# Down-weight high parts moved ahead of the result evictions in a mixture-of-experts decoder step

## The diff under test

ScalarE makes the four slices of the next down weights directly after the block's last down product, then the two evictions, then it waits for these and issues the store. Before, the evictions came first and the store was issued between D0 and D1. VectorE's order stays as it was. At the end of an iteration, `own.restart()` (a wait for the engine's own counter, which this loop does not use, and its clearing) is left out on both engines.

```diff
 # VectorE, one_block
                     split(e + 1, "D1")
                 if more:
                     b_hid(dve.snap(n + 1), 0)
-                own.restart()
...
 # ScalarE, one_block
                 act.wait_ge(s("down_done"), n)
+                if more and splits:
+                    split(e + 1, "D0")
+                    split(e + 1, "D1")
                 act.wait_ge(s("y_stored"), act.snap(16 * n))
                 A.activation(yb[:, 0:BANK], bank[6][:, :], ACT.Copy).then_inc(s("bank6_free"), 1)
                 if more:
                     A.activation(yb[:, BANK:], bank[7][:, :], ACT.Copy).then_inc(s("bank7_free"), 1)
-                if more and splits:
-                    split(e + 1, "D0")
                 act.wait_ge(s("bank6_free"), act.snap(n + 1))
                 act.wait_ge(s("bank7_free"), act.snap(n + 1))
                 act.dma_start(y_rows[bass.ds(b * P, P), :], yb).then_inc(s("y_stored"), 16)
-                if more and splits:
-                    split(e + 1, "D1")
                 if more:
                     b_silu(act.snap(n + 1), 0)
                 else:
                     for k in range(KC // 2, KC):
                         final_pg(0, k)
-                own.restart()
```

## The program it belongs to

```python
y = jnp.zeros_like(t)
for e in range(N_EXPERTS):
    hid = jax.nn.silu(t @ w_gate[e]) * (t @ w_up[e])      # 1024 -> 512
    y = y + comb[:, e:e + 1] * (hid @ w_down[e])          # 512 -> 1024
```

## The kernel as it stood

| what | before |
|---|---|
| median of 3 runs | 1089.42 us (1087.49 to 1089.66) |
| the profiled execution | 1084.62 us, span 1082.9 us |
| busy share: PE, DVE, ACT | 95%, 63%, 48% |
| PE's weight load waiting for the product `sg` of VectorE, 500 to 930 us | 19.9 us in 25 waits |
| blocks (evictions of bank 6, 521 to 944 us) | 24 |

### Profiler output for the unedited kernel

The page is one execution under the profiler, slowest core; times in us unless marked ns, Lnnn a source line. Parts: engine busy times, 40 slices in busy tenths (PEclk is TensorE's granted clock), DMA queues, the critical chain, the costliest instruction groups (busy, mean ns, idle before and its releaser), DMA issues.

```text
span 1082.9 us, 15206 instructions
## 1 busy us (share of the span) xinstructions
PE 1031.5 (95%) x5065; PEld 837.8 (77%) x5066; DVE 682.1 (63%) x1098; ACT 517.0 (48%) x907; POOL 194.9 (18%) x336
## 2 busy tenths in 40 slices
PE   6999999999899999997999999999999999988996
PEld 5877699987667788875877888777788888866884
DVE  4422466740967765467599477999945753577764
ACT  6733322031312121256688467898845662463332
POOL 2711001100012221311001000100000000076641
PEclk9999999999999999997999999999999999998999
DMA  8994320210623362446599676999957744253531
GB/s 343 277 285 74 104 80 1 79 63 20 198 73 121 94 243 92 146 152 245 182 384 380 245 291 223 385 363 402 375 214 293 273 175 166 76 192 121 180 108 44
DMA packets 72247, 210.06 MB, mean 194 GB/s; under 512 B 10895, under 2 KB 36111, under 8 KB 59274
## 3 DMA queue, kind: packets, MB, share of 16 engines
q1 hardware_dynamic: 62090, 175.07, 45.4%
q0 software_dynamic: 6512, 21.77, 6.0%
q10 hardware_dynamic: 3600, 12.62, 2.9%
HBM read 170.79 MB, written 38.65 MB: 193 GB/s over the span
## 4 chain that ended last, share of the span: by engine, by line
PE 71%; DVE 11%; ACT 8%; issue 5%; DMA 2%; DVEq 1%; POOL 1%; ACTq 0%; another core or an unknown queue 0%; POOLq 0%; SPq 0%
PE bank L639 10%; PE bank L641 10%; PE bank L640 9%; ACT w_hi L2044 5%; PE bank L633 4%; PE bank L664 4%; PE bank L666 4%; PE bank L665 4%; PE bank L735 3%; PE bank L736 3%; PE bank L737 3%; PE bank L886 2%; PE bank L888 2%; PE bank L887 2%; DVE w_lo L1609 2%
## 5 line engine op out<-in xcount | busy, mean ns | idle before, releaser
L1609 DVE SCALAR_TENSOR_TENSOR w_lo<-raw_gu,cols,w_hi 128x512 fp32r<-128x512 f32 x256 | 173.7, 746 | 7.0 <-issue 3.1
L2044 ACT ACTIVATE w_hi<-raw_gu,cols 128x512 fp32r<-128x512 f32 x256 | 161.9, 713 | 9.6 <-issue 9.6
L639 PE MATMUL bank<-w_hi,xh 128*128 128x512 f32 x384 | 152.6, 397 | 2.0 <-DVE xl L1115 2.0
L641 PE MATMUL bank<-w_hi,xl 128*128 128x512 f32 x384 | 150.4, 392 | 0.0
L640 PE MATMUL bank<-w_lo,xh 128*128 128x512 f32 x384 | 150.2, 391 | 0.0
L639 PEld LDWEIGHTS bank<-w_hi,xh 128*128 128x128 f32 x384 | 72.6, 189 | 16.7 <-issue 2.4
L641 PEld LDWEIGHTS bank<-w_hi,xl 128*128 128x128 f32 x384 | 72.5, 189 | 15.6
L640 PEld LDWEIGHTS bank<-w_lo,xh 128*128 128x128 f32 x384 | 72.6, 189 | 14.4
L1115 DVE TENSOR_TENSOR w_lo<-raw_d,w_hi 128x1024 fp32r<-128x1024 f32 x64 | 74.1, 1220 | 12.2 <-ACT w_hi L2047 12.2
L639 PE MATMUL bank<-w_hi,hid_hi 128*128 128x512 f32 x192 | 79.0, 412 | 0.0
L1649 DVE TENSOR_TENSOR sg<-bank,sg 128x256 f32<-128x256 f32 x48 | 20.1, 419 | 92.5 <-ACT sg L2062 92.5
(11 more groups left out here) (390 smaller groups left out, 2172.8 us busy)
## 6 DMA issues: line engine op xcount, KB each, us to landing
raw_gu<-in_w_gate_up SPq DMA_DIRECT2D x64, 1024.0 KB, 6.9
raw_d<-in_w_down_rows SPq DMA_DIRECT2D x32, 1024.0 KB, 7.3
y_rows<-yb ACTq DMA_DIRECT2D x24, 512.0 KB, 5.5
raw_w<-in_w_in_blocks SPq DMA_DIRECT2D x20, 512.0 KB, 6.9
y_rows<-ones SPq DMA_DIRECT2D x16, 512.0 KB, 6.6
xr<-in_x_prompt_t SPq DMA_DIRECT2D x8, 512.0 KB, 9.4
xst<-in_x_prompt SPq DMA_DIRECT2D x8, 512.0 KB, 10.2
raw_o<-in_w_out SPq DMA_DIRECT2D x8, 512.0 KB, 3.4
```

The source lines that it names most:

```text
L639: nc.tensor.matmul(out, lh(k), rh(k), start=(k == 0), stop=False)
L641: last = nc.tensor.matmul(out, ll(k), rh(k), start=False, stop=(k == (K or len(ks)) - 1))
L1609: ins = V.scalar_tensor_tensor(out=gu_lo[:, k, half, :], in0=raw_gu[half][:, k, :], scalar=gain(e, k), in1=gu_hi[:, k, half, :].bitcast(F3 ...
L2044: ins = A.activation(gu_hi[:, k, half, :], raw_gu[half][:, k, :], ACT.Copy, scale=gain(e, k))
```

## A guess before measuring

TensorE was taken to bound several-block experts, the weight split one-block experts. A 4.5 us loss in nine one-block experts, less 1.8 us at six other handovers and the small counter-wait gain, gave +2.6 us: 1092.0 us, range 1085 to 1096.5.

## Timing with the edit

New time over old: 1.0143, so slower.

The changed kernel took 1102.53 us in the median of four runs (1097.99 to 1105.6), the kernel before 1088.45 us beside it: ratio 1.0143, 95% interval 1.0108 to 1.0178. It is slower by 1.1 to 1.4%, and both medians lie above the range that was forecast.

What follows compares the result with a forecast made beforehand.

Steps and rivals of the forecast that it cites:

- The wait at the store: ScalarE's sequencer stands at the store until the evictions end, nothing queued behind; SiLU at 674.7 instead of 673.72 us.
- A one-block expert loses about 0.5 us: At handovers into one-block experts, VectorE's A0 starts at about 676.85 instead of 676.38 us; nine lose 4.5 us.
- the bookkeeping was taken as a fixed time: Between SiLU and ScalarE's A0: A0 follows the loop's bookkeeping at about 676.1 instead of 675.14 us.
- VectorE's low parts come up to 0.8 us sooner: At 15 handovers, VectorE's 0.81 us wait for the first down-weight high part shrinks as evictions leave its way.
- the six handovers into experts of several blocks: Handovers bound by TensorE: its wait for the earlier product shrinks by 0.3 us each, 1.8 us in all.
- The way to the other side: Bookkeeping stays hidden, A0 is not late, VectorE's 0.5 us head start comes through fifteen times: 1082 us; faster 0.22.
- The dropped counter wait: At the end of an iteration, leaving out the wait gains at most a tenth of a microsecond.

## Review

### Why the prediction was wrong

The forecast was 1092.0 us, 1085 to 1096.5, from a loss of 0.5 us in each of nine one-block experts (experts whose tokens fill a single block of 128) and a small gain elsewhere. Measured were 1102.53 and 1097.66 us. The direction and the first mechanism were right; a second cost, about as large, was not in the sum.

**The main cause.** ScalarE's sequencer reaches the store only when the evictions are done, and in the changed kernel nothing is queued behind them. So the SiLU and the loop's bookkeeping, with two loads from the plan, start late, and those loads run right behind a 512 KB store that slows them. VectorE, which needs the SiLU, comes late to its own bookkeeping with the same two loads. Nine intervals between evictions, those that end with a one-block expert, went from 172.5 to 183.5 us in one profile of the changed kernel and to 187.7 us in another. With the store cut to 32 of 1024 columns at the same place they took 179.1 us: 6.5 us of the 11.0 come from the lateness, 4.5 us (8.6 in the other profile) from the loads. With the narrow store moved ahead of the last weight slice as well they took 171.7 us: with both causes taken away, the whole loss is gone.

**The wait at the store: right.** It was argued that the sequencer stands at the store's wait, that the arithmetic ends no later than before, and that the SiLU and A0 (the first part of the next expert's gate and up weights) come about 1 us late. The trace has the store issued 0.23 us behind the last eviction, ScalarE idle 0.69 us before the SiLU, and A0 behind that. The Trainium skill, page "Perfetto Trace Analysis", sections "DVE / Act Engine Instruction (TENSOR_ADD, Activation, etc)" and "DMA Instruction — HWDGE (DVE, Sync)", states that a compute instruction is pushed into a queue and waits there while the sequencer goes on, but that a DMA's semaphore wait holds the sequencer itself. The traces agree: before, the store went out at 670.28 while later slices were still to be computed, ahead of the arithmetic; after, the SiLU behind the store started 0.12 us after the end of the store's issue (705.73 and 705.85).

**"A one-block expert loses about 0.5 us": mis-sized.** Measured with the narrow store, so without the slow loads: 0.73 us (179.1 less 172.5, over nine), and 0.83 us against the old order with the unused counter's wait dropped (171.6). The error is in moving A0 along with the SiLU. Before, the bookkeeping had begun 0.24 us ahead of the SiLU's start (673.48 against 673.72), since the sequencer was ahead; after, it begins 0.08 us behind it (573.10 against 573.02). These are the two starts before, and the start of ScalarE's work behind the last down product, the first eviction:

```profile
668.97 0.58 ACT L2096 ACTIVATE yb<-bank 128x512 f32<-128x512 f32 x1
...
673.48 0.05 ACTq L381
...
673.72 0.29 ACT sg L2062
```

From the start of that work (before, the first eviction; after, the first down slice) to A0 it was 6.17 us before (668.97 to 675.14) and 7.30 us with the narrow store (559.66 to 566.96): 1.13 us late instead of the 0.97 that was forecast. VectorE's A0 was 0.69 us late instead of 0.47.

**The step that failed: the bookkeeping was taken as a fixed time.** Its 1 us before A0 was read off the kernel before, where the first plan load starts 3.4 us behind the store and takes 0.29 us. Moved to 0.8 us behind the store the loads took up to 0.98 and 1.44 us in ScalarE, and VectorE's own up to 1.48 us. This term of 4.5 to 8.6 us was missing altogether.

**"VectorE's low parts come up to 0.8 us sooner": right, and worth little here.** VectorE's wait for the first down slice, 12.2 us in 15 handovers, disappeared. The forecast gave the six handovers into experts of several blocks 1.8 us; the fourteen intervals outside the one-block experts went from 249.6 to between 248.0 and 248.2 us, a gain of 1.4 to 1.6 us, in five of the six profiles with the evictions moved, and to 249.2 us in the other. In one-block experts what was left of the head start with both costs removed brought nothing, 171.7 against 171.6 us: in that kernel the last two slices come behind the evictions, VectorE still waits 6.5 us for them, and it goes from its last low part into its own bookkeeping before its A0.

**The way to the other side.** The forecast named 1082 us for the case that the bookkeeping stayed hidden. The nearest run, with the store ahead of the last weight slice and cut to 32 columns, took 1085.27 us against 1086.96 us, a gain of 1.7 us and not of some 7. No run had the whole head start together with a hidden bookkeeping, so what that would give is not shown.

**The dropped counter wait: right for one iteration, mis-sized in the sum.** It was put at no more than a tenth of a microsecond an iteration, but the sum of +2.6 us holds only a tenth for all of them. Dropped alone it left the time at a ratio of 1.0006 and took 1.0 us off the 422.2 us between the first and the last eviction, 0.1 us in each of the nine one-block intervals.

### What to carry to other kernels

A DMA that waits for work of its own engine belongs where that engine still has arithmetic queued behind the wait; put last, it exposes everything that the sequencer does next, here 0.73 us at each of nine handovers. When a transfer is moved, look at what the sequencers read from memory shortly afterwards: a load of 0.3 us became one of up to 1.6 us when it started within 1.5 us of a 512 KB store's issue. A fixed cost read from a profile, such as a loop's bookkeeping, is fixed only for the neighbours that it had there.

### What the runs showed of the hardware that was not expected

- A sequencer's load of one value from on-chip memory took 0.27 to 0.50 us in ScalarE in the kernel before and with a store of 16 KB in its way, but up to 0.98 and 1.44 us with a store of 512 KB issued about 0.8 us earlier, and 1.2 us in the median (1.6 at most) with that store 1.5 us earlier. Both ScalarE, which issued the store, and VectorE, which issues no DMA in this loop, were slowed, so it is not only the issuing queue that is busy. In the kernel before, a load of 1 MB of weights issued 0.8 us ahead of the plan load (673.54 and 674.34) left it at 0.28 us. Which path the store and the plan loads share stays open; no run issued the store from another queue.
- The bookkeeping between two experts is 1.7 us long in ScalarE's sequencer (673.48 to 675.14) and 2.05 us in VectorE's, and it costs time as soon as the arithmetic no longer hides it. In the chain of waits after, VectorE's sequencer starts it at 706.35 and its A0 starts at 708.40, while ScalarE's path alone would have released it at about 708.3 (707.58 and one slice of 0.7 us). Undoing the lateness of one of the two would have left the other: with the SiLU, and so VectorE, ahead of the store, the shortest one-block interval went only from 19.86 to 19.71 us.
